# Layer 0's first projections taken by slices of the feature dimension

## The diff under test

In layer 0 the ADA tiles of scale and shift go in pairs, feature tile by feature tile, through the ring of six; each pair gives one column of scale and one of shift. U's weights are stored as four blocks "UK" of 256 input features x 1024 output columns, in place of four of 1024 x 256. As the tile k of H is made, all eight output tiles of U and the two of KV sum its product into PSUM; PE takes U's slice k, then KV's slice k-1. The loads are interleaved: COND, X, then the pairs with the UK and KV blocks among them. Then come Q 0, ZV 0 to 3, Q 1 to 3. The layer norm of ZV moves to stand behind the Q products in layer 0. 80 ADA tiles are still spread over the later blocks, those of U to other places. Layer 1 keeps its order of products; there the root and the layer norm of ZV move within U. The core of the diff:

```diff
-ADA_DOTS = {"ZV": (2, 3, 3, 3), "U": (1,) * 4, "Q": (1,) * 4, "GA": (3,) * 4, "GB": (3,) * 4, "PA": (3, 2, 3, 2),
-            "PB": (1, 2, 1, 2), "O": (1,) * 4, "UP": (0, 1) * 5 + (0,)}
-ADA_DOTS_DOWN = (2, 1, 1)
+ADA_DOTS = {"ZV": (2, 3, 3, 3), "Q": (1, 2, 1, 1), "GA": (3, 4, 3, 4), "GB": (3,) * 4, "PA": (3, 2, 3, 2),
+            "PB": (2, 1, 2, 1), "O": (2, 1, 2, 1), "UP": (1, 1, 0, 1, 1, 0, 1, 1, 0, 1, 0)}
+ADA_DOTS_DOWN = (1, 1, 1)
+STARTED = ("KV", "U")
...
-        if parts:
+        if parts and kind != "START":
             add_sums(l)
+
+    def add_started():
+
+        add("START", 0, 0)
+        for m in range(DT // 2):
+            blocks.append((0, "UK", m, DT))
+        blocks.append((0, "KV", 0, DT))
+        users[-1].blocks = list(range(len(blocks)))
+        users.append(User("KV", 0, 0, [DT // 2]))
+        for i in range(4):
+            users.append(User("U", 0, i, [DT // 2 - 1]))
 
     def add_sums(l):
 
@@ -148,17 +161,19 @@
         add("RMS", l, i)
         if i:
             add_sums(l)
-        else:
-            for n in (SC1, SH1):
-                add("ADA", 0, n)
         add("NORM", l, i)
 
     for l in range(DEPTH):
         add_norm(l, 2 * l)
-        add("KV", l, 0, 1)
+        if l == 0:
+            add_started()
+            add("Q", l, 0, 1)
+        else:
+            add("KV", l, 0, 1)
         for kind in ("ZV", "U", "Q"):
             for i in range(4):
-                add(kind, l, i, 1)
+                if l or kind == "ZV" or kind == "Q" and i:
+                    add(kind, l, i, 1)
...
+            fixed = {"RMS": 3, "KV": 2, "U": u.i % 2}
+            u.slot = fixed[u.kind] if started(u) or p == 0 else min(slots, key=lambda n: last_use[n])
...
+    if u is None or u.kind == "START" or started(u):
+        return []
+    if (u.l, u.kind, u.i) == (0, "Q", 0):
+        return list(range(u.blocks[0] + 1, u.blocks[0] + ahead + 1))
+    return [b + ahead for b in u.blocks]
...
+            def load_tile(q):
+
+                if q >= ADA_RING:
+                    sp.wait_ge(ada_sum, q - ADA_RING + 1)
+                sp.dma_start(ADA[:, q % ADA_RING], ada0[first_dots[q]] if q < FIRST else ada[q - FIRST]).then_inc(ada_loaded[q % ADA_RING], 16)
+
+            def load_pair(k):
+                load_tile(2 * k)
+                load_tile(2 * k + 1)
+
+            def load_block(b):
+                kt = blocks[b][3]
+                sp.dma_start(WS[w_slot[b]][:, 0:kt], weights[offsets[b]:offsets[b + 1]]
+                             .rearrange("(p k n) -> p k n", p=P, k=kt)).then_inc(w_loaded[w_slot[b]], 16)
+
             sp.dma_start(COND[:], cond.to_broadcast([P, D])).then_inc(cond_in, 16)
-            for n, j in enumerate(first_dots):
-                if n == DT // 2:
-                    sp.dma_start(X[:], x).then_inc(x_in, 16)
-                sp.dma_start(ADA0[:, j, :], ada0[j]).then_inc(ada0_in[j], 16)
+            sp.dma_start(X[:], x).then_inc(x_in, 16)
+            load_pair(0)
+            load_block(0)
+            load_pair(1)
+            load_block(DT // 2)
+            load_pair(2)
+            load_block(1)
+            load_pair(3)
+            load_pair(4)
+            load_block(2)
+            load_pair(5)
+            load_pair(6)
+            load_block(3)
+            load_pair(7)
             for b, (l, kind, i, kt) in enumerate(blocks):
-                if (l, kind, i) == (0, "U", 0):
-                    sp.wait_ge(mod_ready, ADA_FIRST)
+                if b <= DT // 2:
+                    continue
+                if (l, kind, i) == (0, "ZV", 2):
                     sp.dma_start(LN[0][:], ln[0:1].to_broadcast([P, 2, SGU])).then_inc(ln_in, 16)
-                if (l, kind, i) == (0, "Q", 0):
+                if (l, kind, i) == (0, "Q", 1):
...
+            def start_u(k):
+
+                pe.wait_ge(h_plain, k + 1)
+                w = WS[w_slot[k // 2]][:].rearrange("p k n -> p (k n)")
+                if k % 2 == 0:
+                    wait_loaded(pe, k // 2)
+                for i in range(4):
+                    for a in range(2):
+                        c = k % 2 * SGU + (2 * i + a) * P
+                        ins = mm(result(user("U", 0, i))[:, a], w[:, c:c + P], HF[0][:, k], start=k == 0 and a == 0,
+                                 stop=k == DT - 1 and a == 1)
+                if k % 2:
+                    ins.then_inc(w_done, 1)
+
+            def start_kv(k):
+
+                u = user("KV", 0, 0)
+                b, n = u.blocks[0], NI[0]
+                w = piece(b)
+                pe.wait_ge(h_ready, k + 1)
+                if k == 0:
+                    pe.wait_ge(w_hi, pieces.index(b) + 1)
+                    wait_lo(pe, b)
+                for j in range(2):
+                    wc = slice(j * P, (j + 1) * P)
+                    dst = PS[:, 2 * u.slot + j, 0:n]
+                    mm(dst, WH[:, w, k, wc], H[:, k, 0, :], start=k == 0, stop=False)
+                    mm(dst, WH[:, w, k, wc], H[:, k, 1, :], start=False, stop=False)
+                    ins = mm(dst, WL[w_slot[b]][:, k, wc], H[:, k, 0, :], start=False, stop=k == DT - 1)
+                if k == DT - 1:
+                    ins.then_inc(w_done, 1)
...
+                if u.kind == "START":
+                    for k in range(DT):
+                        start_u(k)
+                        if 0 < k < DT - 1:
+                            start_kv(k - 1)
+                        if k == DT - 2:
+                            start_kv(k)
+                    start_kv(DT - 1)
+                    before = user("KV", 0, 0)
...
+                        if i == 0:
+                            act.wait_ge(shift_ready, k + 1)
                             shift = mod_cols(l, SH1)[:, k:k + 1]
-                            if halved(l, "KV"):
-                                A(H[:, k, 0, c0 - IN0[l]:], NT[:, k % 4, 0:m], ACT.Identity, bias=shift).then_inc(h_hi, 1)
+                            A(HF[l][:, k], NT[:, k % 4, MAIN0[l] - c0:m], ACT.Identity, bias=shift).then_inc(h_plain, 1)
+                            A(H[:, k, 0, c0 - IN0[l]:], NT[:, k % 4, 0:m], ACT.Identity, bias=shift).then_inc(h_hi, 1)
...
+            def values_root(u):
+
+                if u.root:
+                    act.wait_ge(ln_var, u.l + 1)
+                    A(SD[:], MV[:, :, 1], ACT.Sqrt, bias=EPSC[:, 0:1]).then_inc(ln_root, 1)
...
+            def scale_column(k):
+
+                ada_dot(2 * k - FIRST)
+                dve.wait_ge(ada_sum, 2 * k + 1)
+                link(v.scalar_tensor_tensor(WSC[:, k:k + 1], ADA_SUM[:, first_dots[2 * k]:first_dots[2 * k] + 1], column(0, V_N1 + k),
+                                            WB[:, k:k + 1], ALU.mult, ALU.add))
+
+            def shift_column(k):
+
+                ada_dot(2 * k + 1 - FIRST)
+                dve.wait_ge(ada_sum, 2 * k + 2)
+                v.tensor_tensor(mod_cols(0, SH1)[:, k:k + 1], ADA_SUM[:, first_dots[2 * k + 1]:first_dots[2 * k + 1] + 1],
+                                column(0, V_ADAB + SH1 * DT + k), ALU.add).then_inc(shift_ready, 1)
+
+            def first_low(k):
+
+                dve.wait_ge(h_hi, k + 1)
+                v.scalar_tensor_tensor(H[:, k, 1, :], NT[:, k % 4, 0:NI[0]], mod_cols(0, SH1)[:, k:k + 1], H[:, k, 0, :],
+                                       ALU.add, ALU.subtract).then_inc(h_ready, 1)
+
+            def first_norm(rms, u):
+
+                dve.wait_ge(cols_in, 16)
+                link(v.scalar_tensor_tensor(WB[:], COL[:, V_ADAB + SC1 * DT:V_ADAB + (SC1 + 1) * DT], 1.0,
+                                            COL[:, V_N1:V_N1 + DT], ALU.add, ALU.mult))
+                for k in range(2):
+                    scale_column(k)
+                    shift_column(k)
+                consume(rms)
+                for k in range(2):
+                    norm_tile(u, k)
+                first_low(0)
+                halve(DT // 2)
+                for k in range(2, DT):
+                    scale_column(k)
+                    norm_tile(u, k)
+                    first_low(k - 1)
+                    shift_column(k)
+                first_low(DT - 1)
...
             def layer_norm(l, kb):
 
+                if kb == 0:
+                    dve.wait_ge(ln_root, l + 1)
+                    link(v.reciprocal(RSV[:], SD[:]))
+                    dve.wait_ge(ln_in, 16 * (l + 1))
...
             dve.wait_ge(cond_ready, 1)
-            for n, j in enumerate(first_dots):
-                if n == ADA_FIRST * DT - 4:
-                    consume(users[0])
-                if n == ADA_FIRST * DT - 2:
-                    dve.wait_ge(cols_in, 16)
-                    consume(ada_users[SC1])
-                    norm_ahead(users[3])
-                dve.wait_ge(ada0_in[j], 16)
-                v.tensor_tensor_reduce(ADA0[:, j, :], ADA0[:, j, :], COND[:], 1.0, 0.0, ALU.mult, ALU.add,
-                                       accum_out=ADA_SUM[:, j:j + 1]).then_inc(ada0_sum, 1)
```

(75 more changed lines are left out.)

21 lines of the change are left out of this document (7 added, 14 removed).

## What the kernel has to compute

```python
mod = (silu(c) @ ada_w[l] + ada_b[l])[:, None, :]
sh1, sc1, g1, sh2, sc2, g2 = jnp.split(mod, 6, axis=-1)
h = rms_norm(x, norm1_w[l]) * (1 + sc1) + sh1
proj = h @ w_in[l]                         # 1024 x 5376
q, k, v, z, gates = split(proj)            # z is split into u ("U") and v ("ZV"), each gelu'd
y_attn = sliding_window_attention(rope(q), rope(k), v, sinks)
y_sgu = spatial_gating(gelu(z), ...)       # layer norm of ZV, mixed over rows, times U
merged = sigmoid(ga) * (y_sgu @ proj_a) + sigmoid(gb) * (y_attn @ proj_b)
x = x + g1 * (merged @ w_out)
h2 = rms_norm(x, norm2_w) * (1 + sc2) + sh2
x = x + g2 * conv_ffn(h2, ...)             # 1024 -> 2816 -> 1024
```

## Where the time went without the edit

| | before |
|---|---|
| median of 2 runs | 665.1 us (664.66 to 665.54) |
| the profiled execution's own time | 668.14 us |
| span of its slowest core, core 2 | 666.4 us (cores 658.1 to 666.4) |
| mean granted clock of core 2 | 0.965 |
| PE busy | 596.6 us, 90% |
| DVE busy | 398.5 us, 60% |
| ACT busy | 218.1 us, 33% |
| DMA | 197.56 MB, mean 296 GB/s, the weights' and ADA tiles' queue 87.3% |

### One profiled run, no edit

How to read it: one execution, slowest core, us unless ns; L and a number is a source line. 1 busy time by engine, 2 the same in 40 slices (tenths; PEclk the granted TensorE clock), 3 DMA queues, 4 the chain that set the end, 5 groups by cost and what they waited for, 6 DMA issues and landing times.

```text
span 666.4 us, 13165 instructions; the slowest of 8 cores (658.1 to 666.4 us)
## 1 busy us (share of the span) xinstructions
PE 596.6 (90%) x5526; PEld 550.6 (83%) x5526; DVE 398.5 (60%) x887; ACT 218.1 (33%) x463; POOL 17.9 (3%) x30
## 2 busy tenths in 40 slices
PE   0409999999999999889999989987999999989996
PEld 0209999988899999789999989986998889967773
DVE  0778946787867745788998879853254411231212
ACT  1338112223323000367677465312122321022212
POOL 0000001012000000000000110000000100000000
PEclk9958999999999999989999979987999999989999
DMA  8999999987599999837778799999999989999970
GB/s 167 347 342 314 336 302 342 317 298 254 221 322 341 343 328 333 321 112 254 243 249 280 221 345 344 319 345 343 348 342 329 335 286 314 338 323 341 337 264 17
DMA packets 36251, 197.56 MB, mean 296 GB/s; under 512 B 5088, under 2 KB 5728, under 8 KB 19296
## 3 DMA queue, kind: packets, MB, share of 16 engines
q1 hardware_dynamic: 35760, 196.16, 87.3%
q10 hardware_dynamic: 432, 0.55, 0.7%
HBM read 196.43 MB, written 0.26 MB: 295 GB/s over the span
## 4 chain that ended last, share of the span: by engine, by line
PE 80%; DMA 8%; DVE 5%; SPq 4%; issue 2%; ACT 1%; DVEq 0%; ACTq 0%
PE PS L721 43%; PE PS L701 12%; PE PS L702 5%; DMA ADA<-ada 5%; SPq L562 4%; PE PS L739 3%; PE PS L755 3%; DMA WS<-weights 3%; PE PS L647 3%; PE PS L845 2%; PE PS L844 2%; PE PS L846 2%; PE PS L674 2%; PE PS L857 2%; DVE WL L1115 1%
## 5 line engine op out<-in xcount | busy, mean ns | idle before, releaser
L721 PEld LDWEIGHTS PS<-HF,WS 128*64 128x64 f32 (+1 forms) x2164 | 184.3, 163 | 22.2 <-issue 18.7
L721 PE MATMUL PS<-HF,WS 128*64 128x66 f32 (+3 forms) x2164 | 193.7, 267 | 5.9 <-ACT HF L954 3.1
L1127 DVE CUSTOM_DVE_ANT_0 ADA<-ADA,COND 128x1024 f32<-128x1024 f32 x80 | 96.0, 1225 | 19.8 <-DMA ADA<-ada 19.8
L701 PE MATMUL PS<-H,WH 128*128 128x392 f32 x352 | 104.0, 367 | 4.3 <-DVE H L1186 4.3
L702 PE MATMUL PS<-H,WL 128*128 128x196 f32 x352 | 89.5, 254 | 0.0
L1115 DVE TENSOR_TENSOR WL<-WS,WH 128x2048 fp32r<-128x2048 f32 (+1 forms) x39 | 86.7, 2228 | 1.5 <-ACT WH L905 1.4
L905 ACT ACTIVATE WH<-WS 128x2048 fp32r<-128x2048 f32 (+1 forms) x39 | 72.4, 1868 | 37.4 <-DMA WS<-weights 35.9
L701 PEld LDWEIGHTS PS<-H,WH 128*128 128x128 f32 x352 | 67.0, 190 | 4.6 <-issue 4.5
L702 PEld LDWEIGHTS PS<-H,WL 128*128 128x128 f32 x352 | 68.1, 194 | 0.0
L701 PE MATMUL PS<-FF,WH 128*128 128x388 f32 x176 | 55.7, 385 | 5.4 <-DVE WL L1115 2.9
L1367 DVE SCALAR_TENSOR_TENSOR CV<-PS,COL,CV 128x194 f32<-128x194 f32 (+1 forms) x88 | 24.8, 344 | 51.7 <-ACT CV L997 51.7
(11 more groups left out here) (156 smaller groups left out, 717.5 us busy)
## 6 DMA issues: line engine op xcount, KB each, us to landing
WS<-weights SPq DMA_DIRECT2D x129, 1024.0 KB, 11.5
ADA<-ada SPq DMA_DIRECT2D x96, 512.0 KB, 12.4
WS<-weights SPq DMA_DIRECT2D x4, 768.0 KB, 13.6
LN<-ln SPq DMA_DIRECT2D x2, 1024.0 KB, 16.3
X<-x SPq DMA_DIRECT2D x1, 1296.0 KB, 18.2
MIXW<-mixw SPq DMA_DIRECT2D x2, 512.0 KB, 15.0
MIXB<-mixb SPq DMA_DIRECT2D x1, 784.0 KB, 11.6
CST<-consts SPq DMA_DIRECT2D x1, 768.0 KB, 29.1
```

The lines of the kernel that those rows point to most:

```text
L701: mm(dst, WH[:, w, k, wc], x2, start=done + k == 0, stop=False)
L721: ins = mm(PS[p0:p0 + width, 2 * u.slot + j, 0:n], WS[w_slot[b]][:, k, c:c + width], src[:, done + k, c0:c0 + n], start=done + k == 0, sto ...
L1127: v.tensor_tensor_reduce(tile, tile, COND[:], 1.0, 0.0, ALU.mult, ALU.add, accum_out=ADA_SUM[:, n:n + 1]).then_inc(ada_sum, 1)
```

## Measured

The kernel now needs 1.4% more time.

| | before | after |
|---|---|---|
| median of all timed runs | 665.88 us (6 runs) | 674.94 us (7 runs) |
| ratio to before, 95% interval | 1 | 1.0136 (1.0119 to 1.0153) |
| slowest core of the profiled execution | 666.4 us | 672.2 us (core 1) |
| mean of its eight cores | 661.4 us | 666.2 us |
| PE / DVE busy, slowest core | 596.6 / 398.5 us | 605.2 / 401.1 us |

The changed kernel is slower by 1.4%, some 9 us; the profiled executions differ by 5.8 us on the slowest core.

What follows compares the result with a forecast made beforehand. The prediction took PE, busy without a gap from 60 us, to set the time, with DMA's 573 us not binding the whole. Sum: 665 - 20 (earlier start) + 3 (waits for weights) = 648 us, range 643 to 656.

Steps and rivals of the forecast that it cites:

- PE is idle at the start, DMA is full, and PE is busy without a gap from 60 us on: Start of the kernel: PE works on products only from 50 us, DMA is saturated at 339 to 352 GB/s.
- Whatever PE work moves ahead of that point comes off the end: Before 60 us: U's 64 matmuls, 21 us, move ahead and shorten the kernel, as long as weights keep up.
- The gain of 20 us at the start: End of KV and U: about 81.5 us in work before, 61 to 62 us after; gain about 20 us.
- The last pair of tiles: Start, ADA tiles: some 15.6 MB lie ahead of the last pair; at about 340 GB/s it lands near 54 us.
- what stands behind the last pair: Start: one 1.2 us dot, two half-microsecond ScalarE passes, U's last slice 2.6 us, KV's 1.6 us; DVE perhaps a little behind.
- KV's last slice: End of the start: 6 matmuls, started 0.27 us apart, 1.6 us.
- PE waits some 3 us for weights in ZV, Q or GA: After the start: PE runs 20 us further ahead in a DMA stream nearly full until 140 us; costs some 3 us.
- DMA needs 573 us in all, so it does not bind the whole: Whole kernel: 197.56 MB at 0.345 take 573 us, so DMA is not the bound.
- strongest way to the other side: Start: PE's slices at half clock, DVE's per-tile chain falls behind, full stream returns the rest in waits; 660 us.

## Afterwards

### Why the prediction was wrong

The prediction was 648 us (643 to 656) and faster; the kernel took 674.9 us for 665.9, a ratio of 1.0136. The main cause is a part of the change that the prediction did not cost at all. U's matmuls, 21 us in which PE asks nothing of VectorE, were the cover under which VectorE did the layer norm of ZV, 7.7 us. With U gone into the start, the layer norm went among the Q products. There VectorE had 4.4 us free in the kernel before (busy 14.79 of 19.2 us from Q 1 to the first MIX, core 2), and the norm's last part now stands directly ahead of MIX, which needs it. Put there alone, in the kernel before, it makes that kernel 1.0178 of its time (1.013 to 1.0226), 12 us slower, through one 7.2 us wait of PE for the norm and its aftermath. In the changed kernel it is not the whole: with the norm cut to 8 of 1024 columns 5.5 us come back by the ratio (1.0052), and 8 us when ten ADA tiles, eight of them ahead of MIX, are moved behind the first G as well (0.9998 for 1.0121). The rest lies with these tiles, their late arrival and the work of their dots, which the runs do not separate.

Point by point (MIX, PA, G and D stand for the first matmul of these products in layer 0, MIX 0 and MIX 1 for the first two parts of MIX; "the ten tiles moved" is the changed kernel with ten ADA tiles fewer ahead of the first G; times are means over the cores unless a core is named):

- "PE is idle at the start, DMA is full, and PE is busy without a gap from 60 us on": right. "Whatever PE work moves ahead of that point comes off the end" was the step that failed. It looked at PE and DMA, the two engines that were full, and not at what the moved work had covered. A stage without PE waits tells only that VectorE was in time in that order.
- The gain of 20 us at the start was 15 us (U's end would have stood at 60.4 + 21.2 = 81.6 us in before, and came at 66.6 us on the slowest core). The last pair of tiles was to land near 54 us and U and KV to be done at 61 to 62 us, a short tail behind it. The pair's tiles landed at 57.6 and 58.9 us on that core, but neither DMA nor VectorE held the end: PE did. It could begin with the first tile of H, at 35.3 us, and had no gap from there to the end:

```profile
35.27 8.44 PE L836 MATMUL PS<-HF,WS 128*128 128x196 f32 x32 [5.26 <-ACT HF L1030]
```

```profile
35.30:66.60 31.30, 31.30 (x177) 31.30 (x178) 25.53 (x51) 6.70 (x15) 0.00 (x0) 0.91 0.92 291
```

  On all eight cores it started between 32.0 and 37.6 us and took 31.0 to 31.5 us, some 3 us of them because the first 18 matmuls came 0.33 us apart in place of 0.16 (granted clock 0.69 from 35 to 45 us, 1.00 behind it). The prediction added what stands behind the last pair and left out what PE can do ahead of it. VectorE was just quick enough: two dots, norm, low half and two small steps per feature tile, 3.8 us a tile, where PE took 3.5. (KV's last slice, put at 1.6 us from rows at the low clock, took 1.0.)
- "PE waits some 3 us for weights in ZV, Q or GA": the size and the engine were wrong. Between 100 and 150 us PE waited 10.8 us, for VectorE. On the slowest cores 15 us were won and the span still grew by 5.8 us, so what was put at 3 us measured some 21. What the full DMA stream delayed was the ADA tiles: VectorE waited 12.5 us for them between 60 and 125 us (core 1; in before, core 2, it was 8.1 us up to 140 us), and through its queue they delayed the rest. With the ten tiles moved the first MIX came 5.3 us earlier; with the layer norm cut to 8 columns, 4.8 us; with both, 9.7 us.
- Part of the wait is order and not load. With the ten tiles moved PE waits 7.1 us for the norm on every core. With the norm cut to 8 columns as well it still waits 2.1 us, because the norm's last part stands behind the rotation of Q 3 in VectorE's list. Here VectorE was not late (it had waited 0.29 us for Q 3's product), and yet MIX stood behind both (core 0, with 17 tiles in UP):

```profile
124.89 0.59 DVE L1348 STREAM_SHUFFLE TMP<-PS 128x392 f32<-128x392 f32 x1
...
127.30 0.22 DVE L1504 SCALAR_TENSOR_TENSOR VT<-VT,RSV,LN 68x8 f32<-68x8 f32 x1
```

```profile
127.58 1.60 PE L933 MATMUL PS<-MWM,VT 128*128 128x128 f32 x12 [2.08 <-DVE VT L1504]
```

  The norm's last part ahead of that rotation, or MIX later among PE's products, is the obvious remedy and was not tried.
- Not foreseen were the two prices behind the stall. PE's clock fell after each idle spell: MIX 0's 16 matmuls took 3.69 us at a granted clock of 0.50, MIX 1's the same number in 1.90 us at 1.00 (core 1), and the stage from MIX to PA took 75.8 us for 70.8. And the DMA queue was held for 33.6 us by ADA tiles for which VectorE had not yet made room, so the stream fell behind. At the end of O the weights of the first G came late, ScalarE waited for them ahead of the squares of the next norm, and PA to G took 80.1 us for 74.2. With the ten tiles moved, and the tiles inside PA, PB and O the same, the hold in the Q stage was 8.9 us (core 4) and the stage took 75.9 us; with the narrow norm alone the hold was 25.8 us (core 2) and the stage 80.0 us. So the stage goes with the hold, but no run changed the hold alone. ScalarE's rows on after's core 1:

```profile
280.07 1.91 ACT L981 ACTIVATE WH<-WS 128x2048 fp32r<-128x2048 f32 x1 [5.38 <-DMA WS<-weights]
...
281.88 0.61 ACT L987 ACTIVATE SQ<-X 128x196 f32<-128x196 f32 x2
```

- "DMA needs 573 us in all, so it does not bind the whole" holds as a total and misleads as an argument: in D the DMA engines were busy all the time (share 1.00, 337 to 339 GB/s). With 9 ADA tiles in it D took 51.0 us (53.6 and 54.3 us in the two runs with 17 tiles in UP) and PE had no gap; with 12 (before) it took 57.2, with 15 62.7, about 2 us a tile. The change had moved three tiles out of D, and these 6 us are all that kept it from being slower still.
- The "strongest way to the other side" named PE at half clock and VectorE's chain in the start, and the full stream, at 660 us. The low clock took some 3 us there and the stream delayed the tiles. The mechanism that decided the outcome, VectorE in the Q stage, was not in it, nor in the forecast. The measured change lies within 2%, which got 19 in 100; slower by more got 4, and a small loss was not told from a small gain.

Even with layer norm and tiles both out of the way of Q the kernel only equalled before (0.9998). Then 17 tiles lay in UP, in place of 5 in before, and their dots went with a longer stage from G to D, 115.2 us for 106.4: PA's lead of 9.0 us was spent there, as VectorE was already 0.9 busy between 340 and 360 us in before (17.96 of 20 us). By these runs the 15 us at the start can be kept only if about 8 us of layer norm and the dots of some ten tiles find a place where neither VectorE nor DMA is full. A kernel with the layer norm on another engine was not tried.

### What to carry to other kernels

Before a stage is moved, list what the other engines did under it; the work that it covered needs a new cover, and an engine with 4.4 us free in the stage that inherits 7.7 us of work has none to give. Look, too, for whoever needs the last piece of that work, and what stands ahead of it in the same queue. Read the slack of each engine in the stage that receives the work, not its mean over the kernel, and cost the two ends of a stall as well: the clock after an idle spell, and the loads that are not issued during it. When work is moved to where data still arrive, ask when the engine can begin and how long it needs from there, and not only what is left behind the last piece. Compare traces by landmarks on every core; here 13 us won and lost again cancelled to about 1 us at the first MIX, and a look at the end alone would have shown neither.

### What the runs showed of the hardware

- The granted clock after an idle spell. On after's core 1 PE idled 5.4 us up to 140.75 us, and the granted clock was 0.50 (1.2 GHz) from 141 to 147 us, 0.58 up to 151 us and 1.00 (2.4 GHz) from 151 us on. The Trainium skill, "TensorE: Matmul & The Clock Gate", section "What's actually happening", names these two rates, the lower one for an idle array. The rows agree. MIX 0 and MIX 1, the same 16 matmuls, on that core:

```profile
140.75 3.69 PE L933 MATMUL PS<-MWM,VT 128*128 128x128 f32 x16 [5.42 <-DVE VT L1503]
...
156.02 1.90 PE L933 MATMUL PS<-MWM,VT 128*128 128x128 f32 x16
```

- What it costs. The stage from MIX to PA took 70.8 us on all eight cores of before. With the norm cut to 8 columns and the ten tiles moved, PE idled 2.1 us ahead of MIX on every core of two runs. On 12 of these 16 cores MIX 0 took 2.00 us and the stage 70.9 us; on the other four MIX 0 took 3.5 to 3.6 us and the stage 74.1 us. One core of each kind shows the clock: 1.00 from 127.5 us (core 0 of the run with 17 tiles in UP), 0.54 from 129.8 to 134 us and 0.63 up to 138 us (core 3 of the same run). So the low clock alone is worth 3.2 us here. The changed kernel's stage of 75.2 to 76.3 us, and the 74.2 to 75.5 us of the kernel before with the layer norm in Q, hold more than that; what the rest is was not isolated.
- The pace of D by the tiles that share its stream. First and last start of its matmuls, after (9 tiles, core 1), then before (12, core 2), then the changed kernel with the norm cut to 8 columns and 15 tiles in D (core 0):

```profile
L754 PE MATMUL PS<-FF,WH x176: 353/361/580, 405.7 to 457.8; 128*128 128x388 f32 x176
```

```profile
L701 PE MATMUL PS<-FF,WH x176: 353/362/662, 392.1 to 450.7; 128*128 128x388 f32 x176
```

```profile
L754 PE MATMUL PS<-FF,WH x176: 354/362/447, 392.4 to 454.4; 128*128 128x388 f32 x176
```

  52.1, 58.6 and 62.0 us with the same median matmul of 361 to 362 ns. PE was busy for 52.09 of 52.1, 55.97 of 59 and 52.84 of 62 us, so with 9 tiles PE still set the pace, and with 12 and 15 it did not. A tile of 0.52 MB would take 1.5 us at the 339 GB/s of D (an estimate from these figures); about 2 us a tile were measured.
- From the end of D the rest took 213 to 217 us on every core of every profiled execution, whatever had come before.
